# The mean of a LayerNorm from one matmul over a chunk sum made by GpSimd, in an eight-core GLA / short-convolution decoder step

**Trace summary.** The page is one execution under the profiler, slowest core; times in us unless marked ns, Lnnn a source line. Parts: engine busy times, 40 slices in busy tenths (PEclk is TensorE's granted clock), DMA queues, the critical chain, the costliest instruction groups (busy, mean ns, idle before and its releaser), DMA issues.

```text
span 1635.8 us, 25878 instructions; the slowest of 8 cores (1632.2 to 1635.8 us)
## 1 busy us (share of the span) xinstructions
PE 1548.6 (95%) x8718; PEld 732.3 (45%) x8718; DVE 866.4 (53%) x1358; ACT 572.8 (35%) x940; POOL 259.4 (16%) x266
## 2 busy tenths in 40 slices
PE   5999988999999999999999999999999999999994
PEld 1444544444444444444444445444444444444442
DVE  2455655558644443443657655568644443443557
ACT  2466683146510301302455322256401302202555
POOL 2100101332000000000444000165000000000443
PEclk9999999999999999999999999999999999999997
DMA  9333016995331133033006000190333033000112
GB/s 146 51 78 52 3 52 181 228 246 86 52 52 26 27 53 52 0 52 52 1 1 104 1 1 7 13 144 1 52 52 51 3 52 52 1 1 1 52 53 110
DMA packets 48673, 91.75 MB, mean 56 GB/s; under 512 B 2960, under 2 KB 22544, under 8 KB 46496
## 3 DMA queue, kind: packets, MB, share of 16 engines
q0 software_dynamic: 27760, 54.69, 22.7%
q1 hardware_dynamic: 20784, 35.40, 7.0%
HBM read 127.07 MB, written 17.70 MB: 89 GB/s over the span
## 4 chain that ended last, share of the span: by engine, by line
PE 77%; DVE 9%; issue 6%; DMA 4%; ACT 3%; POOL 1%; DVEq 1%; ACTq 0%; SPq 0%; POOLq 0%
PE pb L525 60%; PE pb L379 3%; DVE xf L1002 3%; PE pb L440 2%; DMA ring<-gla_w_in 2%; PE pb L530 2%; DVE xf L1012 2%; PE pb L369 1%; PE pb L482 1%; PE pb L576 1%; DMA S<-sg 1%; PE pb L578 1%; POOL xb L1170 1%; ACT sqt L759 1%; DVE hq L1029 1%
## 5 line engine op out<-in xcount | busy, mean ns | idle before, releaser
L525 PE MATMUL pb<-xb,ring 128*128 128x512 bf16 x2816 | 613.5, 379 | 4.5 <-DVE hq L1076 4.5
L525 PE MATMUL pb<-hq,ring 128*128 128x512 bf16 x2560 | 571.6, 379 | 0.0
L525 PEld LDWEIGHTS pb<-xb,ring 128*128 128x128 bf16 x2816 | 274.5, 98 | 334.6 <-issue 5.9
L525 PEld LDWEIGHTS pb<-hq,ring 128*128 128x128 bf16 x2560 | 249.9, 98 | 298.6 <-issue 0.2
L759 ACT ACTIVATE sqt<-pb 128x512 f32<-128x512 f32 x264 | 156.5, 595 | 582.2 <-PE pb L525 571.2
L1029 DVE SCALAR_TENSOR_TENSOR hq<-pb,sqt 128x512 bf16<-128x512 f32 x264 | 182.2, 691 | 247.3 <-ACT sqt L759 247.3
L1043 DVE TENSOR_TENSOR xf<-xf,pb 128x512 f32<-128x512 f32 x198 | 135.9, 686 | 179.4 <-PE pb L525 174.0
L1170 POOL TENSOR_SCALAR xb<-xf,prx 128x512 bf16<-128x512 f32 x96 | 151.6, 1582 | 293.9 <-DVE xf L1043 270.7
L1047 DVE SCALAR_TENSOR_TENSOR xf<-xf,prx,pb 128x512 f32<-128x512 f32 x96 | 71.7, 747 | 75.3 <-PE pb L525 75.1
L775 ACT ACTIVATE zsq<-xf,prx 128x512 bf16<-128x512 f32 x96 | 69.1, 722 | 96.9 <-DVE xf L1043 66.2
L1012 DVE TENSOR_TENSOR xf<-xf,rst 128x512 f32<-128x512 f32 x128 | 95.2, 745 | 0.0
(11 more groups left out here) (173 smaller groups left out, 1094.5 us busy)
## 6 DMA issues: line engine op xcount, KB each, us to landing
ring<-mlp_w_up POOLq DMA_DIRECT2D x8, 2048.0 KB, 19.7
ring<-mlp_w_down POOLq DMA_DIRECT2D x8, 2048.0 KB, 17.7
S<-sg SPq DMA_DIRECT2D x16, 512.0 KB, 8.7
xf<-xt SPq DMA_DIRECT2D x4, 2048.0 KB, 16.9
gs<-S SPq DMA_DIRECT2D x16, 512.0 KB, 11.9
yt<-xf SPq DMA_DIRECT2D x8, 1024.0 KB, 3.9
ring<-conv_w_in POOLq DMA_DIRECT2D x3, 2048.0 KB, 18.0
xb<-xt POOLq DMA_DIRECT2D x4, 1024.0 KB, 12.4
```

Of the source, the lines that this page charges most:

```text
L525: ins = pe.matmul(pb[b][:, :], lhsT=wts(name)[:, c, m * 128:(m + 1) * 128], rhs=src[:, c, :], start=(c == 0), stop=(c == NCH - 1))
```

**Timings so far.**

| what | value |
|---|---|
| time, median of 3 runs | 1638.87 us (1637.13 to 1665.12) |
| the profiled execution: its time, its span on the slowest core | 1636.82 us, 1635.8 us |
| TensorE matmul busy | 1548.6 us (95%), 8718 matmuls |
| VectorE, ScalarE, GpSimd busy | 866.4 us (53%), 572.8 us (35%), 259.4 us (16%) |
| chain that ended last, by engine | PE 77%, DVE 9%, issue 6%, DMA 4%, ACT 3%, POOL 1% |
| granted clock, the eight cores | 0.988 to 0.991 |

**Computes.**

```python
D_MODEL, SEQ, DEC_BATCH, DEC_SEQ, D_FF, ALPHA = 1024, 2048, 128, 4, 4096, 4 ** 0.25
def layer_norm(x, g, b):
    mu = mean(x); var = mean(square(x - mu))              # over the 1024 features, eps 1e-5
    return (x - mu) * rsqrt(var + LN_EPS) * g + b
def gla_mixer(x, s0, ...):
    q, k, v, r, gl = split(x @ w_in)                      # 512, 512, 1024, 1024, 16 wide
    log_a = log_sigmoid(gl @ w_gate_up + b_gate) / 16
    o, s = gla_core(q * 128 ** -0.5, k, v, log_a, s0)     # 4 heads, causal, state 128 x 256 a head
    o = o * rsqrt(mean(square(o)) + RMS_EPS) * norm_g
    return (o * silu(r)) @ w_o, s
def conv_mixer(x, buf, ...):
    bg, cg, h = split(x @ w_in); return (bg * conv3(cg * h)) @ w_out
def mlp(x): return square(relu(x @ w_up)) @ w_down
for i in range(2):
    x = layer_norm(ALPHA * x + mixer[i](x), ln1_g[i], ln1_b[i])
    x = layer_norm(ALPHA * x + mlp(x), ln2_g[i], ln2_b[i])
```

**Modification.** For a prompt tile GpSimd no longer makes eight bf16 chunks: it adds the tile's eight float32 chunks in seven dependent additions, the last one written as bf16, and one matmul sums that over the partitions. The bias that the stored x lacks is left out of the sum; three means of it are made once at the start (a small matmul), and enter as constants where the mean is squared and where it is subtracted. The statistics' matmuls come three groups behind their chunk instead of two, and the steps that follow come later by one or more groups, over ten groups instead of eight for the first three norms (`lag_of`). The small tile keeps its sixteen statistics matmuls, in one PSUM bank. In the GLA stage the gate projection is made twice, at partitions 0 to 15 and 32 to 47, and the gate matmuls of two heads are issued one behind the other from these two places; ScalarE does the two exponentials and then the two logarithms. The GLA states lie in memory so that each partition's four heads are one run of 4 KB instead of four of 1 KB.

```diff
-LIN_END = len(LIN) + 18
+LIN_END = len(LIN) + 19
+
+
+def lag_of(ln, c):
+
+    return 5 + (c if ln == 3 else 5 * c // 4)
...
-    sg = din("sg", (NSEQ, 4, 128, 256))
+    sg = din("sg", (NSEQ, 128, 4, 256))
...
-                if k < 4:
+                if k in (0, 2):
                     if k == 0:
                         pe.wait_ge(*s_glT.got(u))
-                    b = rot % 3
-                    rot += 1
-                    claim(b)
-                    pe.matmul(pb[b][:, :], lhsT=wg[:, k * 128:(k + 1) * 128], rhs=glT[:, :], start=True,
-                              stop=True).then_inc(*s_gtp.tick(u, k))
-                    held[b] = s_e1.got(u, k)
+                    claim(rot % 3)
+                    claim((rot + 1) % 3)
+                    for h in (k, k + 1):
+                        b = rot % 3
+                        rot += 1
+                        q = 32 * (h % 2)
+                        pe.matmul(pb[b][:, :], lhsT=wg[q:q + 16, h * 128:(h + 1) * 128], rhs=glT[q:q + 16, :], start=True,
+                                  stop=True).then_inc(*s_gtp.tick(u, h))
+                        held[b] = s_e1.got(u, h)
...
-                    c = i - 2 - POS[name, t, 0]
+                    c = i - 3 - POS[name, t, 0]
                     if not 0 <= c < NCH:
                         continue
-                    bm = 6 + kln % 2
+                    bm = 6 + t % 2
                     if c == 0:
+                        claim(5)
+                    if c == NCH - 1:
                         claim(bm)
-                        claim(5)
-                    pe.wait_ge(*s_zb.got(ln, t, c))
-                    pe.matmul(pb[bm][:, :], lhsT=ones_ln[:], rhs=xb[t][:, c, :], start=(c == 0), stop=(c == NCH - 1))
+                        pe.wait_ge(*s_zb.got(ln, t, c))
+                        pe.matmul(pb[bm][:, :], lhsT=ones_ln[:], rhs=xb[t][:, 2, :], start=True, stop=True)
                     pe.wait_ge(*s_zsq.got(ln, t, c))
                     pe.matmul(pb[5][:, :], lhsT=ones_ln[:], rhs=zsq[c % 2][:, :], start=(c == 0),
                               stop=(c == NCH - 1)).then_inc(*s_stat.tick(ln, t, c))
                     if c < NCH - 1:
                         continue
-                held[5] = s_var.got(ln, t)
-                held[bm] = s_d.got(ln, t, 7)
-                kln += 1
+                    held[5] = s_var.got(ln, t)
+                    held[bm] = s_d.got(ln, t, 7)
 
     def mean_bank(ln, t):
-        return pb[6 + (5 * ln + t) % 2]
+        return pb[5] if t == SMP else pb[6 + t % 2]
...
-                if k < 4:
+                for h in {0: (0, 1), 2: (2, 3)}.get(k, ()):
                     b, rot = rot % 3, rot + 1
-                    gi = 4 * u + k
+                    gi = 4 * u + h
                     if gi >= 2:
                         act.wait_ge(*s_scan.got(gi - 2))
-                    act.wait_ge(*s_gtp.got(u, k))
-                    act.activation(out=e1[gi % 2][:, :], in_=pb[b][:, :], func=AF.Exp, scale=-1.0, bias=nbg(k)).then_inc(*s_e1.tick(u, k))
-                    act.wait_ge(*s_e1.got(u, k))
+                    act.wait_ge(*s_gtp.got(u, h))
+                    act.activation(out=e1[gi % 2][:, :], in_=pb[b][:, :], func=AF.Exp, scale=-1.0, bias=nbg(h)).then_inc(*s_e1.tick(u, h))
+                for h in {0: (0, 1), 2: (2, 3)}.get(k, ()):
+                    gi = 4 * u + h
+                    act.wait_ge(*s_e1.got(u, h))
                     act.activation(out=e1[gi % 2][:, :], in_=e1[gi % 2][:, :], func=AF.Ln, bias=1.0).then_inc(*s_sp.tick(gi))
...
-                act.activation(out=r[:, 0:nn], in_=mean_bank(ln, t)[:, 0:nn], func=AF.Square).then_inc(*s_msq.tick(ln, t))
+                if ln and t < SMP:
+                    ins = act.activation(out=r[:, 0:nn], in_=mean_bank(ln, t)[:, 0:nn], func=AF.Square, bias=mab(ln - 1))
+                else:
+                    ins = act.activation(out=r[:, 0:nn], in_=mean_bank(ln, t)[:, 0:nn], func=AF.Square)
+                ins.then_inc(*s_msq.tick(ln, t))
...
-                                   bias=ln_b(ln, c)).then_inc(*s_lxb.tick(ln, t, c))
-                else:
-                    act.activation(out=xf[t][:, c, :], in_=xf[t][:, c, :], func=AF.Identity, scale=ln_g(ln, c),
-                                   bias=ln_b(ln, c)).then_inc(*s_y.tick(t, c))
+                for c in [c for c in range(NCH) if ln_last(ln, t) + lag_of(ln, c) + 2 == i]:
+                    act.wait_ge(*s_n.got(ln, t, c))
+                    if ln < 3:
+                        act.activation(out=xb[t][:, c, :], in_=xf[t][:, c, :], func=AF.Identity, scale=ln_g(ln, c),
+                                       bias=ln_b(ln, c)).then_inc(*s_lxb.tick(ln, t, c))
+                    else:
+                        act.activation(out=xf[t][:, c, :], in_=xf[t][:, c, :], func=AF.Identity, scale=ln_g(ln, c),
+                                       bias=ln_b(ln, c)).then_inc(*s_y.tick(t, c))
...
+        for ln in range(3):
+            dve.tensor_reduce(out=absum[:, ln:ln + 1], in_=prx[:, 24 + 8 * ln:32 + 8 * ln], axis=mybir.AxisListType.X,
+                              op=ALU.add).then_inc(*s_abs.tick(ln))
...
+        dve.wait_ge(*s_mabp.got())
+        for ln in range(3):
+            dve.tensor_scalar(out=prx[:, 52 + 8 * ln:60 + 8 * ln], in0=prx[:, 24 + 8 * ln:32 + 8 * ln], scalar1=pb[7][:, ln:ln + 1],
+                              scalar2=None, op0=ALU.subtract)
+        dve.tensor_copy(out=prx[:, 76:79], in_=pb[7][:, 0:3]).then_inc(*s_abc.tick())
...
-                c = i - 4 - ln_last(ln, t)
-                if 0 <= c < NCH:
+                for c in [c for c in range(NCH) if ln_last(ln, t) + lag_of(ln, c) == i]:
                     if c == 0:
                         dve.wait_ge(*s_stat.got(ln, t, 7))
                     dve.wait_ge(*s_z.got(LN_NAME[ln], t, c))
-                    dve.wait_ge(*s_zb.got(ln, t, c))
-                    dve.wait_ge(*s_zsq.got(ln, t, c))
                     if ln:
-                        ins = dve.scalar_tensor_tensor(out=xf[t][:, c, :], in0=xf[t][:, c, :], scalar=ab(ln - 1, c), in1=mb[:, :],
+                        ins = dve.scalar_tensor_tensor(out=xf[t][:, c, :], in0=xf[t][:, c, :], scalar=abc(ln - 1, c), in1=mb[:, :],
                                                        op0=ALU.add, op1=ALU.subtract)
                     else:
                         ins = dve.tensor_tensor(out=xf[t][:, c, :], in0=xf[t][:, c, :], in1=mb[:, :], op=ALU.subtract)
                     ins.then_inc(*s_d.tick(ln, t, c))
-                if 1 <= c <= NCH:
-                    r = rst[(5 * ln + t) % 2]
-                    if c == 1:
+                for c in [c for c in range(NCH) if ln_last(ln, t) + lag_of(ln, c) + 1 == i]:
+                    if c == 0:
                         dve.wait_ge(*s_rstd.got(ln, t))
-                    dve.wait_ge(*s_d.got(ln, t, c - 1))
-                    dve.tensor_tensor(out=xf[t][:, c - 1, :], in0=xf[t][:, c - 1, :], in1=r[:, :], op=ALU.mult).then_inc(*s_n.tick(ln, t, c - 1))
+                    dve.wait_ge(*s_d.got(ln, t, c))
+                    dve.tensor_tensor(out=xf[t][:, c, :], in0=xf[t][:, c, :], in1=rst[(5 * ln + t) % 2][:, :],
+                                      op=ALU.mult).then_inc(*s_n.tick(ln, t, c))
...
-                    ins = pool.tensor_copy(out=xb[t], in_=xf[t])
-                elif ln:
-                    ins = pool.tensor_scalar(out=xb[t][:, m, :], in0=xf[t][:, m, :], scalar1=ab(ln - 1, m), scalar2=None, op0=ALU.add)
-                else:
-                    ins = pool.tensor_copy(out=xb[t][:, m, :], in_=xf[t][:, m, :])
-                ins.then_inc(*s_zb.tick(ln, t, m))
+                    pool.tensor_copy(out=xb[t], in_=xf[t]).then_inc(*s_zb.tick(ln, t, m))
+                elif m:
+                    if m > 1:
+                        pool.wait_ge(*s_zb.got(ln, t, m - 1))
+                    pool.tensor_tensor(out=xb[t][:, 2, :] if m == NCH - 1 else zacc[t][:, :],
+                                       in0=xf[t][:, 0, :] if m == 1 else zacc[t][:, :], in1=xf[t][:, m, :],
+                                       op=ALU.add).then_inc(*s_zb.tick(ln, t, m))
...
-        sp.dma_start(out=wg[:], in_=w_gu[:, :]).then_inc(*s_cst.tick(by=16))
+        for q in (0, 32):
+            sp.dma_start(out=wg[q:q + 16, :], in_=w_gu[:, :]).then_inc(*s_cst.tick(by=16))
...
-            sp.dma_start(out=gs[s].rearrange("h d v -> d h v"), in_=S0[b][:, :, :]).then_inc(*s_gsd[b].tick(s, by=16))
+            sp.dma_start(out=gs[s], in_=S0[b][:, :, :]).then_inc(*s_gsd[b].tick(s, by=16))
```

More of the change, by code:

```diff
@@ L120, in emit @@
     yt = dout("yt", (128, 16896))
-    gp = dout("gp", (4, 128, 256))
-    gs = dout("gs", (NSEQ, 4, 128, 256))
+    gp = dout("gp", (128, 4, 256))
+    gs = dout("gs", (NSEQ, 128, 4, 256))
     cpt = dout("cpt", (128, 16))
@@ L152, in emit @@
     prm = at("prm_s", (128, P_TOT), F32, CON)
[L153 to L158, removed]
+    prx = at("prx", (128, 79), F32, CON + 416)
```

(82 more changed lines are left out.)

10 lines of the change are left out of this document (2 added, 8 removed).

**Outcome.** Change in run time: -0.74%.

The changed kernel takes 1626.54 us (median of 6 runs) against 1639.13 us before. The ratio is 0.9926, 95% interval 0.9911 to 0.9940, so the change saves about 12 us, where 36 us had been forecast.

A forecast was written before the change was run, and what follows sets the result against it. The prediction took TensorE as the limit where the change acts (last-ending chain 77% PE). It summed 1638 - 24 - 10 - 6 + 5 + 1 = about 1604 us, a little more off from 4 KB runs, and predicted 1603 us, 1594 to 1616.

The forecast's parts named there:

- TensorE's part: Norms of prompt tiles: 112 of 128 mean matmuls go, 112 x 0.215 us = 24 us off a busy TensorE.
- The give-back in the mixers: Mixers' successive output tiles: VectorE's 2.2 us a chunk exceeds a 1.95 us group, returning 4 to 6 us.
- the way to the other side: GpSimd's two-SBUF-input additions take 2.2 us or more, slow VectorE; late means return the 24 us as waits: about 1632 us.
- row of a busy TensorE: Through the norms TensorE runs eight weight matmuls (1.73 us) and two statistics matmuls (0.21 us each), group behind group.
- The 10 us of idle time: Ahead of the statistics matmuls TensorE idles 15.2 us; one chunk waiting for GpSimd and a third group regain about 10.
- The gates: Gate matmuls hold TensorE 17.8 us; pairs side by side in the array save about 8 us, otherwise nothing; 6 counted.
- Start and tail: Start waits for weights, tail for VectorE and ScalarE; neither gets shorter, and the constants add perhaps 1 us.

**Why the prediction was wrong: right about TensorE, and the saving was eaten where VectorE is the limit.**

**The main cause.** Taking 112 mean matmuls away freed 24 us of TensorE, but only the half that lay in the two MLP norms reached the end. In the two mixers' output stages VectorE is the limit, and the change made VectorE slower: its multiply by the inverse deviation reads two operands from SBUF and, where it comes second, stands until a two-input addition of GpSimd is over. In the GLA output stage it then mostly takes 1.5 us instead of 0.68 us; over the whole kernel the mean went from 745 ns to 908 ns. Two runs show it from either side; each leaves a part of the norm out. With GpSimd's instructions given one input, and longer ones (the running sum left out), the multiply took 735 ns and the kernel 1615.4 us instead of 1626.5 us. With the additions kept and VectorE's step adding the mean from PSUM in place of multiplying by its second SBUF operand (the deviation left out) it took 684 ns and the kernel 1609.8 us. That is 16.7 us less, and it returns the two output stages to 6.4 and 5.1 us below the kernel before, near the 6.0 us that 28 matmuls are worth in each.

The Trainium skill, on the page "SBUF — State Buffer", sections "SBUF: two separate sides" and "Who interferes with whom", says that a VectorE instruction with two SBUF inputs contends with a GpSimd instruction that reads SBUF, and that whichever comes second stands until the first is over. For two-input additions the trace agrees (1.51 us, ending 0.55 us after the addition). For GpSimd's one-input instructions it does not: there the 59 multiplies that met such an instruction and no other copy of GpSimd's took 0.78 us in the mean and 0.95 us at most, beside instructions of 1.59 us, and the measurement decides.

**TensorE's part: right.** 24 us of mean matmuls were forecast as gone. In the MLP norms, where VectorE has time, a stage became 7.1 and 8.2 us shorter, the 6.0 us of the matmuls and some waiting.

**The give-back in the mixers: the step that failed.** The forecast saw that VectorE would be the limit there, at 2.2 us a chunk against a group of 1.95 us, and took 5 us off for it. It took VectorE's 2.2 us from the trace of the kernel before, where GpSimd made short copies or one-input additions, and kept it with two-input additions beside it. In the GLA output stage the multiply took 1.25 us in the mean instead of 0.75 us, and a tile 20.3 us, 2.5 us a chunk, so the two stages gave back their whole 12 us and 3 us more, 15 us where 5 us had been taken off. That such additions might slow VectorE was named as the way to the other side, but tied to GpSimd needing 2.2 us for one. It needed 1.34 us; the slowing needs no late GpSimd. The forecast's row of a busy TensorE came from the last MLP norm, where VectorE is not the limit.

**The 10 us of idle time: not regained.** Of 15.2 us that TensorE had waited ahead of the statistics, 10 us were to come back, as only the last chunk waits for GpSimd and the distance grew to three groups. In the changed kernel it waited 19.0 us there. The hold-up is a large part of that: in the run with VectorE's step reading PSUM it waited 5.3 us. And the third group did not come free. The statistics end a group later, the variance step kept its place in VectorE's order, and VectorE stood there 5.7 us in three tiles instead of 4.1 us, in front of sums that TensorE needs. With the variance put behind one residual sum, in the mixers alone, the kernel took 1619.4 us, 7.2 us less, and the wait was 1.0 us. The third group itself is not the mistake: with two groups, the norm's steps a group earlier and all else as changed, the kernel took 1632.8 us, 6.2 us more; which waits make that up stays open. With the sum undone and the third group kept it took 1644.3 us, 0.29% above the kernel before (interval 0.17% to 0.41%), though VectorE's multiply was short in it, 740 ns. The 16.7 us and the 7.2 us are not to be added; both loosen the same two stages. One more cause was not tested: ScalarE has two buffers for the squares, so each square waits for the statistics of the chunk two before it, and in the GLA output stage ScalarE waited 8.7 us for these matmuls, where it waited for none in the kernel before.

**The gates: right about the array, wrong about the end.** The forecast counted 6 us if the two gate matmuls of a pair ran side by side. They do: four passes in 1.13 us where two took 1.12 us, 9.0 us of TensorE in place of 17.8 us. The Trainium skill, page "TensorE: Matmul & The Clock Gate", section "Part 3: Packing small matmuls — row/col tiling", says that matmuls in different 32-row groups run at the same time, and the trace agrees. But TensorE isn't what ends the GLA stage. With the gates issued singly again the kernel took 1627.6 us against 1626.5 us, 0.9924 and 0.9926 of the kernel before, and its first output sum came at 329.1 us against 329.2 us. TensorE only came earlier to its waits for VectorE: it waited 7.2 us for the copies of v in place of 2.1 us, and on the slowest core its clock stood at the lower of its two levels (1.2 and 2.4 GHz) for 23.9 us of the GLA stage in place of 13.7 us.

**Start and tail: about right.** The first output sum came 0.2 us later, the time behind the last sum grew by 1.2 us; 1 us had been allowed. The 4 KB runs shortened a state's load from 8.7 to 7.1 us to landing and its store from 11.9 to 9.6 us, and the time to the first output sum did not move: TensorE had waited 0.7 us for these loads in all.

**The sum.** By the stages, an estimate of where the 22 us between 1604 and 1626.5 us lie: about 10 us more given back in the mixers than was taken off, 7 us of idle time that did not come back (of the 10 us some 3 us did, in the MLP norms), and 6 us of gates.

**What to carry to other kernels.**

When work moves from TensorE to GpSimd, cost it on VectorE too: a VectorE instruction with two SBUF operands beside a two-input GpSimd instruction can take twice its time (1.51 us instead of 0.68 us), while a step of the same size with one operand in PSUM kept its 0.68 us. Split the forecast by stage and ask in each who ends it; the same 28 matmuls were worth 7 to 8 us where TensorE was the limit and less than nothing where VectorE was. If a producer is moved a step later, look at which in-order engine waits for it and what independent work stands behind that wait.

**What the runs showed of the hardware that was not expected.**

- The hold-up between VectorE and GpSimd depends on the inputs of GpSimd's instruction as well: beside two-input additions of 1.3 us the 59 two-operand multiplies that met one took 1.17 us in the mean and 1.66 us at most, but for one of 2.54 us that met a DMA issue of GpSimd as well; beside one-input instructions of 1.6 us, 59 took 0.78 us in the mean and 0.95 us at most. VectorE's step with one SBUF operand stayed at 0.684 us beside the same additions.
- It goes both ways: an addition that found a multiply running took 1.53 us instead of 1.27 us in the GLA output stage; where VectorE's step had one SBUF operand, the additions took 1.27 us in the mean.
- On the slowest core an idle stretch of 3.1 us on TensorE was followed by 8 matmuls in 3.52 us instead of 1.89 us, with the clock at its lower level (1.2 of 2.4 GHz) for a part of them; the clock fell there on five of the eight cores, and on three it stayed at 1.00 after the same wait. In the kernel before, after a wait of 1.7 us at the same place, it stayed at 1.00 on all eight.
